# A transformer block on eight cores: one block's squares summed on VectorE, the heads' norm reordered, the residual in halves, and the steps placed anew

## The chip, the cores and the metric

The kernel runs on 8 cores of one Trainium2 chip, with one launch. Each core computes 128 of the 1024 tokens; the cores don't exchange anything. The metric is the device time of the slowest core in microseconds. The profile is of one execution, and its page is that of the slowest core, core 4.

## The reference

One layer of a diffusion backbone: adaLN modulation, RMSNorm, one input projection, windowed attention with context keys beside bidirectional gated linear attention (GLA), an output projection and a SwiGLU FFN. What matters here:

```python
ada = silu(c) @ w_ada + b_ada;   sh1, sc1, gt1, sh2, sc2, gt2 = split(ada, 6)
h = modulate(rmsnorm(x, g_pre_mix), sh1, sc1)            # and the same for ctx with c_ctx
q, k, v, gq, gk, gv, gg, zf, zb = split_columns(h @ w_in)
...
gla_lat = rmsnorm(o_f + flip(o_b), g_gla_norm) * silu(gg)  # the norm is over each head's 64 values
y = concatenate([attn_lat, gla_lat]) @ w_out
x = x + gt1 * rmsnorm(y, g_post_mix)
x = x + gt2 * rmsnorm(swiglu(modulate(rmsnorm(x, g_pre_ffn), sh2, sc2)), g_post_ffn)
```

All is fp32. x is (1, 1024, 1024), ctx (1, 256, 1024), w_ada (1024, 6144), the FFN is 2816 wide.

## The kernel before

Tokens come in blocks of 128, feature-major, [128, 8, 128] per block. A core has ten slots for them: OWN (1), PREV (0) and NEXT (2), the two context blocks CTX0 (3) and CTX1 (4), and five far ones (5 to 9), which only feed the states of the GLA. NEAR is the first five in the order OWN, PREV, NEXT, CTX0, CTX1.

Every engine runs its own list of steps strictly in order, with semaphores between the engines. The lists come from one table. `schedule()` (L652) gives each step a place by `WHEN` (first place, distance); sorted, this is TensorE's list, `STEPS`. For ScalarE (ACT), VectorE (DVE) and GpSimd (POOL), `steps_of(engine)` (L770) adds an offset per kind (`WHEN["ACT stat"]`) and one per step (`MOVED`), and sorts again. The places are numbers for sorting; no engine waits for a time. Entries of `MOVED` for 'PE' have no effect, since TensorE reads `STEPS` alone. SyncE issues the loads in the order of the list `LOADS` (L751) on one queue; a load whose place is still in use waits, and so do all behind it. The second part of adaLN's weights is loaded by ScalarE ("ada load").

The start, on TensorE, in order: keep warm "start" (products of zeros), ada 0, ada 1, gates stack, ada turn 0, ada 2, stat OWN, ada turn 1, ada 3, ada turn 2, ada 4, ada turn 3, stat PREV, ada 5, ada turns 4 and 5, ada 6, stat NEXT, ada turn 6, ada 7, keep warm "first norm", ada turn 7, proj q0, proj kv for OWN, PREV and NEXT, stat CTX0. An fp32 product takes two passes, so the trace counts two rows for each product written.

- ada u (L1208 in `strips`): 16 rows over a chunk of w_ada, 1.05 MB. ScalarE copies the rows to `acc` (L1574); the copy of ada u + 2 waits for ada turn u. The turn (L1250) waits for the copy.
- gates stack (L1345 to L1347) needs the identity (0.13 MB) and gates2 (0.07 MB). ScalarE copies (L1587, L1588), VectorE makes six small operations (L1948, L1950, L1952, twice each). Keep warm "first norm" waits for the last of them.
- stat s, the statistic of an RMSNorm: ScalarE squares the block (L1609); for slots in `BY_PE` TensorE sums the squares with eight products with ones (L1259), otherwise VectorE adds over the eight feature tiles ("square", L1851) and TensorE makes one product (L1264). ScalarE makes the root (L1623, L1625), VectorE scales the block (L1858).
- mod (L1863, L1866) ends adaLN's first part, from ada turn 7. VectorE then makes the low halves of kv's weights (L1888) and half of h (L1876); proj q0 (L1277) is the first projection and waits for h.

The end of the mixing: TensorE's list is wo 0, inter 0 (L1461), state 9 1, mix turn 1 (L1473), inter 1, wo 2, mix turn 2, wo 1, wo 3, keep warm "mixed" (L1201), h2 turn (L1502), keep warm "second norm", f in (L1516). `gla out` g normalises four heads: ScalarE squares, VectorE sums (L2127), ScalarE makes the root, VectorE multiplies by the root (L2130) and by the gate (L2134). inter 1 waits for `gla_taken`, the product that reads the accumulator. `post mix` on VectorE scales y (L2150), adds it to x (L2153) and makes the diagonal of the FFN's norm (L2155); on ScalarE it squares both (L1778, L1782).

In the FFN, each of 33 weight pieces of 1.05 MB is split in a high half (ScalarE, L1807) and a low one (VectorE, L2171), and a step of TensorE is 12 products of 512 columns ("f in", L1516, or "f down", L1543).

## Time and profile before

| | |
|---|---|
| time, median of 3 runs | 396.19 us (395.4 to 396.22) |
| the profiled execution's own time | 395.71 us |
| its span, core 4 (all cores: 389.8 to 393.9) | 393.9 us |
| TensorE busy (matmul) | 364.7 us, 93% |
| VectorE, ScalarE, GpSimd busy | 231.6 (59%), 208.5 (53%), 32.9 (8%) |
| chain that ended last | TensorE 89%, DMA 3%, VectorE 3%, issue 2%, ScalarE 1% |
| DMA | 86.13 MB, mean 219 GB/s |

The granted clock row of the page shows TensorE's clock in tenths of 2.4 GHz for 40 slices of 9.85 us. The times of the timeline are microseconds from the start of the span. A line's number is that of the kernel before.

### The profile page before, as it was taken

What the parts mean: (1) busy time and instruction counts of PE and PEld (TensorE: products, weight loads), DVE (VectorE), ACT (ScalarE), POOL (GpSimd) and SP (SyncE); (2) the same over time, 40 slices, a digit from 0 to 9 for tenths busy, and PEclk for the clock granted to TensorE, in tenths of its full rate; (3) what the DMA queues carried; (4) which work ended last, traced back from release to release, by engine and by line L of the source; (5) the groups of instructions that cost most, each with busy time, mean ns of one, the idle gap of its engine ahead of it and who ended that gap; (6) DMA issues with size and microseconds to landing.
All of it is one profiled execution on the core that took longest, in us unless ns stands there. A gap on an engine that the chain in (4) does not pass through costs nothing.

```text
span 393.9 us, 6461 instructions; the slowest of 8 cores (389.8 to 393.9 us)
## 1 busy us (share of the span) xinstructions
PE 364.7 (93%) x2546; PEld 303.7 (77%) x2546; DVE 231.6 (59%) x351; ACT 208.5 (53%) x353; POOL 32.9 (8%) x86
## 2 busy tenths in 40 slices
PE   8399697999999999998899899997999999999993
PEld 6167496699888988887788678985888888888872
DVE  0005677642323245798867377436749888788873
ACT  2123576423473233777784532324588777677562
POOL 1000002971100000000113100000000000000000
PEclk9759989699999999999899999998999999999999
DMA  7999999963683236668700502219899999999501
GB/s 186 313 347 305 294 296 275 291 223 116 250 270 108 106 108 221 209 226 290 247 0 2 213 2 76 88 41 310 328 327 334 343 340 349 341 339 349 227 0 53
DMA packets 13625, 86.13 MB, mean 219 GB/s; under 512 B 1907, under 2 KB 2171, under 8 KB 4124
## 3 DMA queue, kind: packets, MB, share of 16 engines
q1 hardware_dynamic: 11284, 68.95, 53.1%
...
q14 instruction: 9, 0.07, 0.1%
...
## 4 chain that ended last, share of the span: by engine, by line
PE 89%; DMA 3%; DVE 3%; issue 2%; ACT 1%; SPq 0%; DVEq 0%; ACTq 0%
PE ps L1287 27%; PE ps L1516 16%; PE ps L1543 8%; PE ps L1208 6%; PE ps L1277 4%; DMA ada_mem<-in_w_ada 3%; PE ps L1490 3%; PE ps L1201 3%; PE ps L1337 2%; PE ps L1259 2%; PE ps L1234 1%; PE ps L1402 1%; PE ps L1330 1%; PE ps L1250 1%; PE ps L1451 1%
## 5 line engine op out<-in xcount | busy, mean ns | idle before, releaser
L1287 PE MATMUL ps<-arena_r 128*128 128x256 f32 (+1 forms) x840 | 113.6, 293 | 0.0
L1287 PEld LDWEIGHTS ps<-arena_r 128*128 128x128 f32 x840 | 108.0, 194 | 3.6 <-issue 2.9
L2171 DVE TENSOR_TENSOR arena_r<-arena,att_r 128x2048 fp32r<-128x2048 f32 x17 | 38.6, 2284 | 2.3 <-ACT att_r L1807 2.3
L2171 DVE TENSOR_TENSOR arena_r<-arena,ada_mem_r 128x2048 fp32r<-128x2048 f32 x16 | 36.1, 2284 | 1.4 <-ACT ada_mem_r L1807 1.4
L1858 DVE TENSOR_TENSOR arena<-arena,rms 128x1024 f32<-128x1024 f32 x10 | 12.2, 1223 | 40.5 <-ACT rms L1625 40.5
L1516 PE MATMUL ps<-arena_r,gla_mem_r 128*128 128x512 f32 x88 | 34.7, 395 | 0.0
L1807 ACT ACTIVATE att_r<-arena 128x2048 fp32r<-128x2048 f32 x17 | 32.4, 1913 | 3.2 <-PE ps L1543 2.3
L1807 ACT ACTIVATE ada_mem_r<-arena 128x2048 fp32r<-128x2048 f32 x16 | 30.5, 1911 | 2.4 <-PE ps L1543 2.4
L1516 PE MATMUL ps<-ada_mem_r,gla_mem_r 128*128 128x512 f32 x88 | 28.2, 402 | 0.0
L1516 PE MATMUL ps<-att_r,gla_mem_r 128*128 128x512 f32 x88 | 28.1, 400 | 0.0
L1208 PE MATMUL ps<-ada_mem,scol 128*32 128x256 f32 x320 | 23.1, 410 | 5.3 <-DMA ada_mem<-in_w_ada 5.3
L1888 DVE TENSOR_TENSOR arena_r<-arena,arena_r 128x1024 fp32r<-128x1024 f32 (+1 forms) x18 | 21.9, 1255 | 4.7 <-ACT arena_r L1649 4.7
L1277 PE MATMUL ps<-arena,G 128*128 128x256 f32 x80 | 19.9, 406 | 3.9 <-DVE G L1876 3.9
L1649 ACT ACTIVATE arena_r<-arena 128x1024 fp32r<-128x1024 f32 (+1 forms) x18 | 18.4, 1074 | 7.1 <-PE ps L1287 4.8
L1277 PEld LDWEIGHTS ps<-arena,G 128*128 128x128 f32 x80 | 16.0, 204 | 6.4 <-DVE G L1876 4.0
L1516 PEld LDWEIGHTS ps<-arena_r,gla_mem_r 128*128 128x128 f32 x88 | 16.5, 188 | 3.8
L1208 PEld LDWEIGHTS ps<-ada_mem,scol 128*32 128x32 f32 x320 | 8.7, 114 | 13.6 <-DMA ada_mem<-in_w_ada 6.2
L1516 PEld LDWEIGHTS ps<-att_r,gla_mem_r 128*128 128x128 f32 x88 | 16.3, 188 | 3.5
L1516 PEld LDWEIGHTS ps<-ada_mem_r,gla_mem_r 128*128 128x128 f32 x88 | 16.1, 188 | 3.5
L1676 ACT ACTIVATE gla_mem<-ps 128x256 f32<-128x256 f32 x18 | 6.8, 380 | 21.1 <-PE ps L1287 20.7
L1543 PE MATMUL ps<-arena_r,gla_mem_r 128*128 128x512 f32 x44 | 17.4, 394 | 0.0
L1543 PE MATMUL ps<-att_r,gla_mem_r 128*128 128x512 f32 x48 | 15.1, 396 | 0.9 <-DVE gla_mem_r L2179 0.9
...
## 6 DMA issues: line engine op xcount, KB each, us to landing
...
```

The lines of the kernel that those rows point to most:

```text
L1201: pe.matmul(own_ps[:, 0:NARROW], a, b, start=True, stop=True)
L1208: mm = pe.matmul(out[j * STRIP:(j + 1) * STRIP, :], scol[:, k, shift:shift + STRIP], tile[:, k, :], start=(n == 0), stop=(n == KT // STRIP ...
L1277: mm = pe.matmul(ps[:, p % 2, 0:n], h_own[:, k, :], place(UNIT_PLACE[u], n, arena)[:, k, :], start=(k == 0), stop=(k == KT - 1))
L1287: mm = pe.matmul(ps[:, p % 2, 0:n], x[:, b, k, :], w[:, k, :], start=(m == 0), stop=(m == 3 * KT - 1))
L1490: mm = pe.matmul(ps[:, 2 + n, :], mixT[:, x, k, :], w[:, t, n * 512:(n + 1) * 512], start=(k == 0 and i == 0), stop=(k == KT - 1 and i == 2))
L1516: mm = pe.matmul(ps[:, j % 2, :], x[:, t, :], w[:, k, :], start=(t == 0 and m == 0), stop=(t == KT - 1 and m == 2))
L1543: mm = pe.matmul(ps[:, 4 + n, :], aT[:, j % 4, x, t, :], w[:, t, n * 512:(n + 1) * 512], start=(j == 0 and t == 0 and m == 0), stop=(j == ...
L1649: act.activation(high_of(u)[:, 4 * k:4 * k + 4, :], place(UNIT_PLACE[u], WIDTH[u], arena)[:, 4 * k:4 * k + 4, :], ACT.Copy).then_inc(w_hi. ...
L1807: act.activation(f_high[F_HIGH[unit]], f_raw[F_PLACE[unit]], ACT.Copy).then_inc(f_hi.sem, 1)
L1858: dve.tensor_tensor(x, x, rms[:, n % 2, :].unsqueeze(1).broadcast_to([P, KT, P]), ALU.mult).then_inc(normed.sem, 1)
L1888: dve.tensor_tensor(low, raw, high_of(u)[:, 4 * k:4 * k + 4, :].bitcast(F32), ALU.subtract).then_inc(w_lo.sem, 1)
L2171: dve.tensor_tensor(f_low[F_PLACE[unit]], f_raw[F_PLACE[unit]], f_high[F_HIGH[unit]].bitcast(F32), ALU.subtract).then_inc(f_lo.sem, 1)
```

## The change

- `BY_PE` loses NEXT. The squares of NEXT are summed by VectorE (the step "square" of NEXT on VectorE, so far empty) and one product of TensorE, as those of the context and far blocks are.
- The heads' norm (`gla_out` on VectorE) multiplies by the gate first, from the accumulator, and by the root second. `gla_taken` is signalled by the first of the two, which no longer needs the root.
- The residual (`post_mix`) is added in two halves, each squared by ScalarE when it is ready; VectorE adds the two sums (a new small addition) before the root.
- Keep-warm products: start 15 to 17, first norm 6 to 8, mixed 14 to 13, second norm 6 to 5.
- `LOADS` begins with the columns, x PREV, ada 0, ada 2, the identity, x OWN, ada 1, gates2, x NEXT, ada 3, 4, 5, then sink, gain, ada 6 and 7, kv, q0, bias, x CTX0, post mix, rope, x CTX1 and the rest of the constants. Before: columns, ada 2, ada 0, ada 1, sink, identity, x OWN, x PREV, gates2, x NEXT, ada 3, 4, gain, ada 5, 6, 7, kv, bias, q0, x CTX0, rest of the constants, post mix, x CTX1, rope. Later, x 7 and gg1 change places.
- The numbers of `WHEN` and `MOVED` change. Sorted, TensorE's list is the same up to proj gq; then logit 4 goes ahead of proj gv0 OWN, score 1 and suf PREV ahead of proj gv0 CTX1, suf NEXT ahead of proj gg0, state NEXT 1 ahead of turn 6, own sums behind ada row 21. The other engines' lists in the start:

```
ScalarE before: ada 0, square OWN, ada 1, square PREV, square NEXT, stat OWN, ada 2, gates stack, ada 3, ada 4, ada 5, stat PREV, ada 6, stat NEXT, ada 7, split kv
ScalarE after:  ada 0, ada 1, square OWN, square PREV, gates stack, stat OWN, square NEXT, ada 2, ada 3, ada 4, stat PREV, ada 5, ada 6, ada 7, stat NEXT, split kv
VectorE before: stat OWN, gates stack, stat PREV, stat NEXT, mod, split low kv, h OWN
VectorE after:  stat OWN, stat PREV, gates stack, square NEXT, stat NEXT, mod, split low kv, h OWN
```

Further on, ScalarE copies kv of NEXT ahead of the root of stat CTX0, splits wo3 ahead of mix turn 1, and makes the first FFN split ahead of mix turn 2; VectorE makes gla out 0 ahead of state 9 1. In the FFN a few splits go ahead of the turn or product that they stood behind; at its end VectorE makes f act 10 ahead of the last low half.

```diff
-BY_PE = [OWN, PREV, NEXT]
+BY_PE = [OWN, PREV]
-KEEP_WARM = {"start": 15, "first norm": 6, "mixed": 14, "second norm": 6}
+KEEP_WARM = {"start": 17, "first norm": 8, "mixed": 13, "second norm": 5}
...
 LOADS = [
-    ("constant", "cols"), ("ada", 2), ("ada", 0), ("ada", 1), ("constant", "sink"), ("constant", "identity"),
-    ("x", OWN), ("x", PREV), ("constant", "gates2"), ("x", NEXT), ("ada", 3), ("ada", 4),
-    ("constant", "gain"), ("ada", 5), ("ada", 6), ("ada", 7), ("unit", "kv"), ("constant", "bias"),
+    ("constant", "cols"), ("x", PREV), ("ada", 0), ("ada", 2), ("constant", "identity"), ("x", OWN),
+    ("ada", 1), ("constant", "gates2"), ("x", NEXT), ("ada", 3), ("ada", 4), ("ada", 5),
+    ("constant", "sink"), ("constant", "gain"), ("ada", 6), ("ada", 7), ("unit", "kv"), ("unit", "q0"),
...
         def ffn_turn(j):
...
-                pe.wait_ge(x2_ready.sem, 1)
+                pe.wait_ge(x2_ready.sem, 2)
...
         def post_mix():        # ScalarE
...
-            act.wait_ge(x2_ready.sem, 1)
-            act.activation(scrap, x_own[:, :], ACT.Square, accum_out=stats[:, 2:3]).then_inc(x2_root.sem, 1)
-            act.wait_ge(x2_root.sem, 1)
+            for n in range(2):
+                act.wait_ge(x2_ready.sem, n + 1)
+                half = slice(n * D // 2, (n + 1) * D // 2)
+                act.activation(scrap[:, half], x_own[:, half], ACT.Square, accum_out=stats[:, 2 + 4 * n:3 + 4 * n]).then_inc(y_squared.sem, 1)
+            act.wait_ge(y_summed.sem, 2)
             root(stats[:, 2:3], stats[:, 3:4], D).then_inc(x2_root.sem, 1)
...
         def gla_out(g):        # VectorE
...
-            dve.wait_ge(gla_root.sem, gla_root.at(g))
-            m = mix[:, 512 + g * 256:512 + (g + 1) * 256]
-            dve.tensor_tensor(m.rearrange("p (h d) -> p h d", d=HEAD), own_ps[:, cut].rearrange("p (h d) -> p h d", d=HEAD),
-                              gss[:, 1, heads].unsqueeze(2).broadcast_to([P, 4, HEAD]), ALU.mult).then_inc(gla_taken.sem, 1)
-            dve.wait_ge(gla_taken.sem, gla_taken.at(g))
-            dve.wait_ge(gated.sem, 1)
-            dve.tensor_tensor(m, m, gg_own[:, cut], ALU.mult).then_inc(gla_mixed.sem, 1)
+            m = mix[:, 512 + g * 256:512 + (g + 1) * 256]
+            dve.wait_ge(gated.sem, 1)
+            dve.tensor_tensor(m, own_ps[:, cut], gg_own[:, cut], ALU.mult).then_inc(gla_taken.sem, 1)
+            dve.wait_ge(gla_taken.sem, gla_taken.at(g))
+            dve.wait_ge(gla_root.sem, gla_root.at(g))
+            m = m.rearrange("p (h d) -> p h d", d=HEAD)
+            dve.tensor_tensor(m, m, gss[:, 1, heads].unsqueeze(2).broadcast_to([P, 4, HEAD]), ALU.mult).then_inc(gla_mixed.sem, 1)
...
         def post_mix():        # VectorE
...
-            dve.scalar_tensor_tensor(x_own[:, :], work[:, :], stats[:, 1:2], x_own[:, :], ALU.mult, ALU.add).then_inc(x2_ready.sem, 1)
-            dve.wait_ge(x2_root.sem, 2)
+            for n in range(2):
+                half = slice(n * D // 2, (n + 1) * D // 2)
+                dve.scalar_tensor_tensor(x_own[:, half], work[:, half], stats[:, 1:2], x_own[:, half], ALU.mult, ALU.add).then_inc(x2_ready.sem, 1)
+            dve.wait_ge(y_squared.sem, 4)
+            dve.tensor_tensor(stats[:, 2:3], stats[:, 2:3], stats[:, 6:7], ALU.add).then_inc(y_summed.sem, 1)
+            dve.wait_ge(x2_root.sem, 1)
             dve.tensor_scalar(diag, ident, stats[:, 3:4], None, ALU.mult).then_inc(diag_ready.sem, 1)
```

## Rows read from the trace of the kernel before

**Rows 1.** The page: busy time of the engines, and the granted clock in 40 slices.
```profile
PE 364.7 (93%) x2546; PEld 303.7 (77%) x2546; DVE 231.6 (59%) x351; ACT 208.5 (53%) x353; POOL 32.9 (8%) x86
...
PEclk9759989699999999999899999998999999999999
```

**Rows 2.** The chain of waits, 0 to 55 us: start, length, what.
```profile
15.71 1.93 PE ps L1208 x16
...
40.98 2.79 PE ps L1201 x12
```

**Rows 3.** Timeline, 0 to 72 us: start, length, instructions, idling before and what ended it.
```profile
19.98 2.00 PE L1345 MATMUL ps<-gla_mem 33*102 33x512 f32 x2 [2.33 <-issue]
...
26.42 2.82 PE L1259 MATMUL ps<-arena,con 128*128 128x128 f32 x16
...
29.95 0.37 ACT L1574 ACTIVATE acc<-ps 128x256 f32<-128x256 f32 x1
...
31.22 0.68 DVE L1948 TENSOR_TENSOR gla_mem<-ps,gla_mem_r 102x512 f32<-102x512 f32 x1
...
32.52 2.03 PE L1259 MATMUL ps<-arena,con 128*128 128x128 f32 x16
...
33.97 0.49 DVE L1952 SCALAR_TENSOR_TENSOR gla_mem_r<-gla_mem,con,gla_mem_r 102x256 fp32r<-102x256 f32 x1
...
35.90 0.36 ACT L1623 ACTIVATE rms<-ps,epsb 128x128 f32<-128x128 f32 x1
...
36.63 1.23 DVE L1858 TENSOR_TENSOR arena<-arena,rms 128x1024 f32<-128x1024 f32 x1 [2.17 <-ACT rms L1625]
...
37.59 2.05 PE L1259 MATMUL ps<-arena,con 128*128 128x128 f32 x16
...
44.58 2.36 DVE L1888 TENSOR_TENSOR arena_r<-arena,arena_r 128x1024 fp32r<-128x1024 f32 x2
...
48.02 5.41 PE L1277 MATMUL ps<-arena,G 128*128 128x256 f32 x16 [3.91 <-DVE G L1876]
...
62.12 3.62 PE L1277 MATMUL ps<-arena,G 128*128 128x256 f32 x16
```

**Rows 4.** Stretches: busy us (rows) of PE, PEld, DVE, ACT, POOL, clock, DMA share, GB/s.
```profile
15.00:20.00 5.00, 1.96 (x17) 0.65 (x17) 0.00 (x0) 1.66 (x3) 0.60 (x3) 0.50 1.03 339
...
50.00:55.00 5.00, 5.00 (x27) 4.38 (x26) 2.63 (x6) 5.00 (x10) 0.00 (x0) 0.80 1.00 283
```

**Rows 5.** VectorE's sum and TensorE's product behind it: ns shortest/median/longest, whole span.
```profile
L1851 DVE TENSOR_REDUCE ssum<-arena x7: 1945/2009/2051, 56.5 to 181.7; 128x128 f32<-128x1024 f32 x7
...
L1264 PE MATMUL ps<-ssum,con x14: 272/274/582, 61.9 to 189.0; 128*128 128x128 f32 x14
```

**Rows 6.** Timeline, 258 to 302 us, from the heads' norm to the FFN.
```profile
269.63 0.43 DVE L2134 TENSOR_TENSOR mix<-mix,gg_own 128x256 f32<-128x256 f32 x1
...
270.78 2.08 PE L1461 MATMUL ps<-att 128*128 128x256 f32 x4 [0.22 <-DVE att L2119]
...
276.19 0.44 PE L1473 MATMUL ps<-con,mix 128*128 128x128 f32 x2
...
278.89 4.49 DVE L2171 TENSOR_TENSOR arena_r<-arena,att_r 128x2048 fp32r<-128x2048 f32 x2 [1.38 <-ACT att_r L1807]
...
283.30 0.68 DVE L2150 TENSOR_TENSOR gla_mem<-ps,G 128x512 f32<-128x512 f32 x1
...
284.71 1.28 DVE L2153 SCALAR_TENSOR_TENSOR att<-gla_mem,stats,att 128x1024 f32<-128x1024 f32 x1
...
286.03 1.06 ACT L1782 ACTIVATE gla_mem<-att 128x1024 f32<-128x1024 f32 x1 [1.42 <-DVE att L2153]
...
287.78 0.29 DVE L2155 TENSOR_SCALAR gla_mem<-con,stats 128x128 f32<-128x128 f32 x1 [1.78 <-ACT stats L1625]
...
290.01 2.76 PE L1201 MATMUL ps<-con 128*128 128x256 f32 x12
...
291.44 0.69 DVE L2167 TENSOR_TENSOR gla_mem_r<-gla_mem,gla_mem_r 128x512 fp32r<-128x512 f32 x1 [0.76 <-ACT gla_mem_r L1790]
```

More of the change, by code:

```diff
@@ L206 @@
     "ACT state": -0.01,
-    "ACT own sums": 0.27,
-    "ACT own turn": 0.41,
+    "ACT own sums": 0.47,
+    "ACT own turn": 0.44,
     "ACT mix turn": 0.21,
     "ACT f split": 0.69,
-    "ACT f act": -1.5,
+    "ACT f act": -1.59,
     "ACT f turn": 0.23,
@@ L219 @@
     "DVE k split": 0.3,
-    "DVE q split": 5.34,
-    "DVE score": 0.02,
+    "DVE q split": 6.07,
+    "DVE score": -0.06,
     "DVE turn": -0.06,
     "DVE z": -0.12,
-    "DVE logit": 0.03,
+    "DVE logit": 0.05,
     "DVE suf": 0.13,
@@ L251 @@
     "ada first": (-158.63, 7.38),
-    "ada turn": (-147.04, 6.38),
+    "ada turn": (-146.48, 6.38),
     "square first": (-151.84, 14.52),
-    "stat first": (-141.91, 14.83),
+    "stat first": (-141.93, 14.83),
     "warm": (-106.2, 1.3),
-    "gates stack": (-149.4, 1.03),
+    "gates stack": (-149.4, 0.65),
     "mod": -108.63,
-    "split kv": (-45.62, 0.5),
-    "split low kv": (-44.08, 1.0),
-    "h 0": (-43.95, 1.04),
-    "h hi 0": (-40.81, 2.35),
+    "split kv": (-45.72, 0.51),
+    "split low kv": (-61.59, 1.6),
+    "h 0": (-43.86, 1.04),
+    "h hi 0": (-40.81, 2.6),
     "h lo 0": (-34.72, 1.06),
-    "h 1": (-17.51, 0.45),
-    "h hi 1": -12.49,
+    "h 1": (-19.64, 0.45),
+    "h hi 1": -12.98,
     "h lo 1": (-10.22, 2.29),
@@ L281 @@
     "k turn": (9.8, 1.22),
[L282 removed]
+    "q rope": (5.16, 0.87),
     "q split": (6.74, 1.43),
[L284 removed]
+    "q turn": (12.31, 1.18),
     "score": 15.72,
@@ L287 @@
     "weigh": (17.5, 0.99),
-    "attended": (24.68, 0.41),
-    "mix turn": (27.29, 1.81),
+    "attended": (24.68, 0.01),
+    "mix turn": (27.29, 2.3),
     "z near": (8.44, 0.76),
-    "logit near": (9.53, 0.89),
-    "suf outside": (16.94, 0.36),
+    "logit near": (9.55, 0.82),
+    "suf outside": (16.75, 0.13),
     "suf context": (21.1, 1.32),
     "state near 0": (18.82, 2.62),
-    "state near 1": (20.08, 2.78),
-    "own sums": (26.41, 1.54),
+    "state near 1": (20.08, 2.76),
+    "own sums": (26.9, 1.37),
     "own scale": (28.1, 1.1),
-    "own turn": (28.87, 0.69),
+    "own turn": (28.83, 1.05),
     "own spread": (29.56, 0.98),
     "own inner": (30.46, 0.99),
-    "own values": 33.94,
+    "own values": 33.87,
     "gate": (39.2, 1.13),
-    "weights": (33.07, 0.56),
+    "weights": (33.07, 0.5),
     "square": (19.93, 1.0),
-    "stat": (20.99, 1.01),
+    "stat": (21.0, 1.01),
     "h": (22.47, 0.87),
@@ L330 @@
     "split gv0 far": (25.62, 0.01),
-    "split low gv0 far": (27.37, 0.01),
+    "split low gv0 far": (27.37, 0.15),
     "split gv1 far": (29.8, 0.63),
@@ L395 @@
     ('ACT', 'gate'): -9.906,
-    ('ACT', 'gates stack'): 7.59,
+    ('ACT', 'gates stack'): 7.44,
     ('ACT', 'h hi', 1): 16.94,
@@ L466 @@
     ('ACT', 'weights'): -0.02,
-    ('DVE', 'ada row', 10): 0.03,
-    ('DVE', 'ada row', 11): 0.19,
+    ('DVE', 'ada row', 10): 0.053,
+    ('DVE', 'ada row', 11): 0.29,
     ('DVE', 'ada row', 13): -0.6,
@@ L473 @@
     ('DVE', 'ada row', 8): -0.47,
-    ('DVE', 'ada row', 9): -0.273,
+    ('DVE', 'ada row', 9): 0.147,
     ('DVE', 'ada', 10): 0.077,
@@ L495 @@
     ('DVE', 'gate'): -10.54,
-    ('DVE', 'gates stack'): 23.79,
+    ('DVE', 'gates stack'): 23.803,
     ('DVE', 'gla out', 0): 0.98,
@@ L505 @@
     ('DVE', 'logit', 2): 0.04,
+    ('DVE', 'logit', 3): 0.123,
     ('DVE', 'logit', 4): 2.586,
@@ L522 @@
     ('DVE', 'score', 4): 0.06,
+    ('DVE', 'score', 5): 0.133,
     ('DVE', 'score', 7): 0.1,
@@ L525 @@
     ('DVE', 'split low', 'gv0 far'): -0.973,
-    ('DVE', 'split low', 'gv0'): -4.03,
+    ('DVE', 'split low', 'gv0'): -2.47,
     ('DVE', 'split low', 'gv1 far'): -0.373,
@@ L554 @@
     ('PE', 'ada row', 13): -0.26,
-    ('PE', 'ada row', 14): 1.19,
+    ('PE', 'ada row', 14): -0.66,
     ('PE', 'ada row', 15): -0.04,
@@ L582 @@
     ('PE', 'f in', 9, 0): -2.05,
-    ('PE', 'gates stack'): -0.9,
+    ('PE', 'gates stack'): -9.19,
     ('PE', 'h2 turn'): 46.81,
-    ('PE', 'inter', 0): -0.48,
-    ('PE', 'inter', 1): 0.053,
+    ('PE', 'inter', 0): -0.75,
+    ('PE', 'inter', 1): 1.013,
     ('PE', 'k turn', 1): -0.56,
-    ('PE', 'k turn', 2): 0.3,
+    ('PE', 'k turn', 2): -0.927,
     ('PE', 'k turn', 3): -0.46,
-    ('PE', 'k turn', 4): -0.81,
-    ('PE', 'keep warm', 'first norm'): -8.167,
+    ('PE', 'k turn', 4): -0.19,
+    ('PE', 'keep warm', 'first norm'): 3.823,
     ('PE', 'keep warm', 'mixed'): -5.673,
```

222 lines of the change are left out of this document (120 added, 102 removed).

## The prediction, made before the change was run

> **What bounds the kernel now.** I read four views in this order. The page says that TensorE is busy 93% of the span and that most of its clock row stands at 9 [rows 1]: work put on TensorE, and every wait in front of it, costs time, while work taken off the other engines is worth nothing by itself. The chain of waits, cut to the first 55 us, shows where that isn't the whole story: the chain enters TensorE with the second adaLN chunk (ada 1) at 15.71, and stays there up to the keep-warm matmuls before the last turn (40.98) [rows 2]. The timeline of this start gives the order in detail [rows 3]: the gates' matmuls from 19.98 (their weights are the last thing to land), three statistics (L1259) at 26.42, 32.52 and 37.59, the first projection at 48.02 after 3.91 us of idling behind VectorE. The table by stretches gives what the DMA moves there, 0.34 MB/us, and the granted clock: 0.50, so 1.2 GHz, from 15 us on, and 0.80 as the mean of 50 to 55 [rows 4]. The timeline of the change from mixing to FFN shows the last long stretch that waits on other engines [rows 6]. In the FFN behind it TensorE runs back to back, and VectorE's and ScalarE's splits go on beside it.
>
> **Part 1, the start: the loads.** Ahead of ada 1 and with it, SyncE's queue holds now the columns (0.04 MB) and three chunks of 1.05 MB, 3.2 MB. After the change it holds x PREV, ada 0, ada 2, the identity, x OWN and ada 1: 4.4 MB, so 1.2 MB more. At 0.34 MB/us that is 3.5 us, at the 0.30 that 3.2 MB by 15.7 us imply with a late start nearly 4; I take 3.7, so ada 1 lands near 19.4. Ada 0 has 0.5 MB less ahead of it and lands some 1.5 us earlier, which buys nothing, since ada 1 is next in TensorE's order and the gates come behind it. Gates2 stands at the same place in bytes (4.4 MB), near 19.7. So TensorE begins ada 1 at 19.5 instead of the gates at 19.98, and the gates at 21.4: 1.4 us later, at 1.2 GHz. The clock rose to 2.4 GHz some 8 us after the gates' start (inside the statistic at 26.42, 2.82 us long where the same 16 matmuls take 2.03 at the full clock) [rows 3]; if it rises at the same moment, the debt is ada 1's own work, 0.9 us at the full clock: the first statistic ends near 30.1 instead of 29.2. The two more start products (four passes) lie under the wait for ada 0: nothing, or up to 0.8 us where they end after it, and then under the wait for ada 1.
>
> **Part 2, the start: ScalarE's new order.** The copy of ada 2's rows stood at 29.95. It is now behind the first root (L1623 and L1625, 0.7 us from 35.90 on) and the third block's square (L1609; 1.06, as long as L1782, which has its size [rows 6]). The root starts at 30.2, the square at 30.9, the copy ends at 32.35. TensorE's ada turn 2 wants it at 31.45: a stall of 0.95 us [rows 3]. The second statistic then begins near 34.5 instead of 32.52 and ends at 36.4. Its root now stands before the copy of ada 5: it ends at 37.2.
>
> **Part 3, the start: the third block's squares over VectorE.** Removed from TensorE: 16 passes, 1.9 of the 2.05 us [rows 3]. Added: a sum on VectorE (L1851), 2.0 us in the trace for the later blocks, with one small statistic of 0.35 us behind it [rows 5]. The sum is the first thing that TensorE's third statistic waits for, and VectorE does it after two others. VectorE's order was stat OWN, gates stack, stat PREV, stat NEXT. The gates' six instructions filled 31.22 to 34.46, while VectorE had nothing else to do [rows 3]. The new order is stat OWN, stat PREV, gates stack, square NEXT, stat NEXT. VectorE idles until 37.2, scales PREV (1.23, to 38.4), does the gates (3.24, to 41.65) and sums (2.0, to 43.65). TensorE, with ada 5, two turns and ada 6 done at 39.5, stands for 4.2 us and begins the third statistic at 43.7 instead of 37.59: 6.1 us late. Queued behind that wait on TensorE: ada turn 6, ada 7, the keep-warm matmuls, ada turn 7, and so mod, the low half of kv's weights (2.36 us at 44.58 [rows 3]), h and the first projection; none of it is reached otherwise. The loads issued after ada 2 and ada 3 start 1 to 2 us later and are still there in time. The sum of the start: +6.1, less 1.65 (2.0 less 0.35) for the statistic, plus 0.9 for four more keep-warm passes (12 took 2.79 [rows 2]): +5.35.
>
> Of VectorE's sum the Trainium skill has a rule too: "VectorE: DVE Perf Modes", section "The perf-mode tier table (the rule you actually need)", says that tensor_reduce has only the one-element mode, that of an fp32 tensor_tensor. By it 1024 elements would take what L1858 takes, 1.23 us, and the start's sum would be 0.8 us smaller; the trace doesn't agree, its seven sums take 1.95 to 2.05, and I go by those.
>
> **Part 4, the clock.** A new idle stretch of 4.2 us is about as long as the 3.91 us that end at 48.02, after which the 16 matmuls at 48.02 took 5.41 us; the same 16 took 3.62 at 62.12 [rows 3]. That is 1.8 us lost to 1.2 GHz. TensorE did some 24 us of work without a gap before the old stretch and will have done 20 before the new one. Bounds: 0 (the gap falls so that the clock holds) to 2.7. I take 1.8, since the gap is so near in length; the old stretch keeps its own loss. Start: +7.1. The bounds of the start are +3.3 (no later landing, no stall on the copy, no clock loss: then only gates and sum after PREV's scaling, 41.7 instead of 37.6, less 1.65, plus 0.9) and +8.5 (2.7 of clock, a landing 0.5 later).
>
> **Part 5, 50 to 260 us.** In ScalarE's order the root of stat CTX0 goes behind two copies of kv (0.3 us in a stretch where VectorE is full): +0.2. The other exchanges (score 1 and suf 0 ahead of one projection, logit 4, own sums, rope on GpSimd, the loads of x and gg1) hand TensorE work that is ready: 0, and from -0.8 to +0.8 as a bound, an estimate: TensorE idles 29 us in all (393.9 less 364.7 [rows 1]), most of them in the first 70. The cover is the projections, 3 us each.
>
> **Part 6, the heads' norm.** The product with the gate now runs while ScalarE makes the root, and the product with the root comes last: of two products of 0.43 us behind the root one is left, -0.43; VectorE no longer does state 9 first, -0.25. So mix turn 1 comes 0.65 earlier, but inter 1 waits for the states (at 270.78) [rows 6], so only 0.1 is left of it. For the second half of the heads the norm binds: inter 1, then VectorE's low half of wo3, then the norm, and mix turn 2 comes at 275.7 instead of 276.19: -0.5 [rows 6], if inter 1 (2.08 us at 1.2 GHz, an estimated 1.04 at 2.4) runs at the full clock or wo 2 keeps up; else -0.1. ScalarE's first FFN split now comes before mix turn 2, so VectorE's two low halves, which ended at 283.38 [rows 6] and held L2150 back to 283.30, end near 282.5. From there -0.7.
>
> **Part 7, the residual by halves.** Was 1.28 (L2153), 1.06 and 0.19 for square and its reading, root, diag, 284.71 to 288.07 [rows 6]. Halves overlap: product and sum by halves 0.68 each (L2150's size), two squares of 0.6 and 0.1 to 0.2 for each reading, a small add of 0.15: 3.25 instead of 3.36 us, -0.1. The two fewer passes of mixed keep-warm (0.43) would end at 287.4 and no longer decide much; h2 turn begins at 287.4 instead of 288.12. The last keep-warm row ends just behind the first FFN operand (292.13): two passes fewer are worth 0.3 of their 0.46. Parts 6 and 7: -1.05, bounds -0.2 and -2.9 (with the clock kept high over inter 1 and wo 2, 1.5 more, and all of the 0.43).
>
> **Part 8, FFN.** A low half (2.25 us each [rows 6]) goes ahead of some products with silu and turns. Each such product has a whole half of "f in", 2.8 us, until TensorE wants it, and VectorE had waited before those splits: 0, bound +0.4.
>
> **Sum.** +7.1 + 0.2 - 1.05 = +6.3 on the profiled execution's own 395.71 us (span 393.9 and 1.8 around it): 402.0. That execution lies 0.5 below the median of 396.19. I forecast 402.2.
>
> **Rivals.** (a) The start costs less: ada 1 isn't missed and the clock holds, but the order on VectorE still binds: +3.3 + 0.2 - 1.05, 398.4. For it: landings are worked out only from bytes; against: 3.9 us of idling cost clock on every core. (b) Dearer: the clock falls twice and longer, and CTX0's statistic meets a full VectorE: +8.5 + 0.8 - 0.4, 404.8. (c) Faster: at the heads' norm the clock no longer falls. Inter 1 at 1.04 us and wo 2 at its full-clock time, with parts 6 and 7 at their bound, give -2.9; that decides the sign if TensorE waits for the third statistic until 41.0 at the latest and keeps its clock (41.0 is 3.4 late, less 1.65, plus 0.9 and 0.2, is 2.9), which needs the gates' block to be over before PREV's scaling: then the sum ends at 40.4 and all comes to -0.7, 395.4. Against it: engines work strictly in order, and the gates stand behind PREV's root. (d) The third statistic is late, but the projections behind it catch up because something else than TensorE (a landing) sets 50 to 80 us: 396.5. Against: after 20 us the chain of waits enters no DMA again, and loads of this stage are issued when TensorE frees their place, so they shift with it.
>
> **How the numbers follow.** The forecast has 0.64, (a) 0.14, (b) 0.08, (c) 0.09, (d) 0.05. Slower, the first three, 0.86; within 0.2% (some 0.8 us, about what a measurement can tell from no change), (d), 0.05; faster, (c), 0.09; (c)'s own time lies at the very edge of that bound. The range, 398.0 to 405.2, takes in (a) and (b) and leaves (c) and (d) out.
>
> **What would show it.** In the changed trace: ada 1's row near 19.5 and no gates' row before 21; VectorE's L1948 to L1952 behind the second L1858; a TensorE wait of about 4 us ended by L1851, before the third statistic near 43.7; the first projection at 54 to 56 instead of 48.02, with stages behind it shifted evenly by 6 to 8 us; mix turn 2 and L2150 0.5 to 0.8 nearer to the end of wo 0. I'm wrong if the gates' block runs before 36 us, if ada 1 lands before 17, or if the shift shrinks between 60 and 260 us.

## The result, and the profile after

| | before | after |
|---|---|---|
| time, median of 4 runs each, taken together | 395.79 us (395.27 to 396.22) | 403.65 us (402.83 to 405.35) |
| profiled execution, own time | 395.71 us | 402.83 us |
| its span, slowest core | 393.9 us (core 4) | 400.7 us (core 5) |

The changed kernel is slower: ratio 1.0203, 95% interval 1.0159 to 1.0247, so 8.0 us (6.3 to 9.8). The forecast was 402.2.

To see where it went, I read four marks off TensorE's timeline on each of the eight cores: the start of the gates' products, of the third statistic, of proj q0 and of inter 0; then h2 turn, the first "f in" and the end. The table gives the median over the cores, for the experiments too. "Between" is third statistic to proj q0. In many executions of the experiments some cores were granted a clock of 0.81 over more than 100 us of the middle and took some 17 us longer; the last column is the median time of the executions without such cores, with their number ("none" where there was none), and the column "q0 to inter 0" leaves such cores out.

The experiments ran on four chips, and the kernel before, run beside them, had times of its own: 397.7 (one) beside e1, e2, e3 and e5; a median of 396.5 (8) beside e4, e7, e8 and e9; 396.6 (10) beside e11, e12 and e13; 397.9 (5) beside the last one, e14. Times of different rows can therefore differ by 1 to 2 us for no reason of the kernel; the marks and the ratios say more.

| kernel | gates | third stat | proj q0 | between | q0 to inter 0 | inter 0 to h2 turn | to f in | time |
|---|---|---|---|---|---|---|---|---|
| before | 19.35 | 37.48 | 47.91 | 10.44 | 215.62 | 21.68 | 4.29 | 395.79 (4) |
| after | 20.91 | 43.96 | 56.80 | 12.79 | 216.18 | 21.03 | 3.96 | 403.65 (4) |
| e4_loads | 19.95 | 42.98 | 55.70 | 12.73 | 216.16 | 20.39 | 3.96 | 403.0 (3) |
| e1_gates_first | 21.38 | 41.25 | 51.17 | 9.71 | 215.59 | 21.13 | 3.96 | 399.2 (2) |
| e2_sum_first | 21.09 | 39.89 | 49.98 | 10.09 | 215.06 | 21.23 | 3.96 | none |
| e12_three_back | 19.71 | 38.97 | 49.50 | 10.09 | 216.00 | 21.09 | 3.96 | 396.6 (5) |
| e5_filled | 21.20 | 44.00 | 53.73 | 9.73 | 215.85 | 21.13 | 3.96 | 401.7 (3) |
| e3_by_pe | 21.55 | 40.47 | 51.77 | 11.30 | 215.77 | 21.08 | 3.96 | none |
| e8_wo3_behind | 21.29 | 44.15 | 56.66 | 12.70 | 215.54 | 21.07 | 3.96 | 403.5 (1) |
| e7_code_only | 19.53 | 37.95 | 48.66 | 10.43 | 215.78 | 21.13 | 4.20 | 397.0 (3) |
| e9_one_choice | 19.61 | 37.98 | 48.48 | 10.14 | 216.01 | 21.70 | 4.29 | 397.2 (6) |
| e13_guard | 20.05 | 38.36 | 46.96 | 8.68 | 217.70 | 21.69 | 4.29 | none |
| e11_best | 19.80 | 37.49 | 47.16 | 9.83 | 215.96 | 21.05 | 4.06 | 393.9 (1) |

The whole loss is in the start: proj q0 is 8.9 us later. The middle is 0.6 longer, mixing end and turn together 1.0 shorter, the FFN the same (101.44 us for 101.49).

The page of the changed kernel, against [rows 1]: TensorE is 2.5 us busier although it does ten passes less, and the fifth slice of the clock row, 40 to 50 us, stands at 6 where it was 9. Both come of the low clock.

```profile
PE 367.2 (92%) x2536; PEld 304.5 (76%) x2536; DVE 233.3 (58%) x354; ACT 207.5 (52%) x355; POOL 30.6 (8%) x86
...
PEclk9859689879999999999999999999899999999998
```

The timeline of the start (core 5; start, length, engine, line, tiles, idling before and what ended it), against [rows 3]. Lines of the changed kernel: L1230 ada, L1367 gates, L1281 statistic by TensorE, L1286 the short one, L1272 turn, L1223 keep warm, L1299 projection; L1882 scaling, L1972 to L1976 gates on VectorE, L1875 the sum.

```profile
19.38 1.93 PE L1230 MATMUL ps<-ada_mem,scol 128*32 128x256 f32 x16 [7.20 <-DMA ada_mem<-in_w_ada]
21.24 2.03 PE L1367 MATMUL ps<-gla_mem 33*102 33x512 f32 x2
...
31.58 1.04 ACT L1631 ACTIVATE arena<-arena 128x1024 f32<-128x1024 f32 x1
...
32.94 0.61 PE L1272 MATMUL ps<-con,acc 128*128 128x2 f32 x4 [0.74 <-ACT acc L1596]
...
34.95 2.03 PE L1281 MATMUL ps<-arena,con 128*128 128x128 f32 x16
...
37.42 0.31 ACT L1647 ACTIVATE rms<-rms 128x128 f32<-128x128 f32 x1
...
37.76 1.23 DVE L1882 TENSOR_TENSOR arena<-arena,rms 128x1024 f32<-128x1024 f32 x1 [4.83 <-ACT rms L1647]
...
38.91 0.68 DVE L1972 TENSOR_TENSOR gla_mem<-ps,gla_mem_r 102x512 f32<-102x512 f32 x1
...
41.65 0.48 DVE L1976 SCALAR_TENSOR_TENSOR gla_mem_r<-gla_mem,con,gla_mem_r 102x256 fp32r<-102x256 f32 x1
...
42.05 1.89 DVE L1875 TENSOR_REDUCE ssum<-arena 128x128 f32<-128x1024 f32 x1
...
44.09 0.77 PE L1286 MATMUL ps<-ssum,con 128*128 128x128 f32 x2 [4.00 <-DVE ssum L1875]
...
44.65 0.85 PE L1272 MATMUL ps<-con,acc 128*128 128x2 f32 x4
...
45.44 1.93 PE L1230 MATMUL ps<-arena,scol 128*32 128x256 f32 x16
...
47.30 5.30 PE L1223 MATMUL ps<-con 128*128 128x256 f32 x16
...
53.41 2.36 DVE L1912 TENSOR_TENSOR arena_r<-arena,arena_r 128x1024 fp32r<-128x1024 f32 x2
...
56.85 5.41 PE L1299 MATMUL ps<-arena,G 128*128 128x256 f32 x16 [3.91 <-DVE G L1900]
```

Read it from the wait of 4.00 us upward: TensorE waits for the sum; the sum began when the gates' six instructions ended; those began when PREV was scaled; and that waited for the root at 37.42. Four things in a row, and VectorE had been idle for 4.8 us before them. The table by stretches shows the price behind the wait (stretch, busy us of the five engines, granted clock, DMA share, GB/s):

```profile
40.00:44.00 4.00, 0.09 (x4) 0.00 (x0) 3.84 (x6) 0.39 (x1) 0.00 (x0) 0.96 1.03 305
44.00:48.00 4.00, 3.91 (x24) 2.56 (x25) 0.00 (x0) 0.57 (x2) 0.00 (x0) 0.50 0.96 239
48.00:53.00 5.00, 4.94 (x20) 4.08 (x18) 1.25 (x2) 2.28 (x4) 0.00 (x0) 0.75 1.00 243
```

The clock holds until TensorE resumes (0.96 over 40 to 44 us) and then stands at 0.50 (1.2 GHz) for all of the next 4 us and half of the 5 behind them. The chain of waits (start, length, what) now runs through VectorE:

```profile
37.76 1.23 DVE arena L1882
...
42.14 1.82 DVE ssum L1875
```

### The profile page after: what moved, and what is told of

Read it like the earlier page. It is cut to its first block, busy times and chain, and to the rows that moved or that the text cites. A ratio compares the mean times of both kernels' runs of the same rounds, so it can differ in the third digit from the quotient of the medians.

```text
span 400.7 us, 6447 instructions; the slowest of 8 cores (396.9 to 400.7 us)
## 1 busy us (share of the span) xinstructions
PE 367.2 (92%) x2536; PEld 304.5 (76%) x2536; DVE 233.3 (58%) x354; ACT 207.5 (52%) x355; POOL 30.6 (8%) x86
## 4 chain that ended last, share of the span: by engine, by line
PE 82%; DMA 8%; DVE 4%; ACT 3%; issue 1%; SPq 1%; DVEq 0%; ACTq 0%
PE ps L1309 27%; PE ps L1538 15%; PE ps L1565 8%; PE ps L1230 5%; DMA ada_mem<-in_w_ada 4%; PE ps L1223 3%; PE ps L1299 3%; PE ps L1512 3%; DMA arena<-in_w_gv 2%; PE ps L1359 2%; DMA arena<-in_w_wo 2%; PE ps L1281 1%; PE ps L1256 1%; PE ps L1352 1%; PE ps L1473 1%
## 5 line engine op out<-in xcount | busy, mean ns | idle before, releaser
L1882 DVE TENSOR_TENSOR arena<-arena,rms 128x1024 f32<-128x1024 f32 x10 | 12.2, 1221 | 44.4 <-ACT rms L1647 44.4
L1538 PE MATMUL ps<-arena_r,gla_mem_r 128*128 128x512 f32 x88 | 34.7, 394 | 0.0
L1230 PE MATMUL ps<-ada_mem,scol 128*32 128x256 f32 x320 | 23.1, 410 | 7.2 <-DMA ada_mem<-in_w_ada 7.2
L1538 PE MATMUL ps<-att_r,gla_mem_r 128*128 128x512 f32 x88 | 28.0, 399 | 0.0
L1299 PE MATMUL ps<-arena,G 128*128 128x256 f32 x80 | 19.9, 406 | 3.9 <-DVE G L1900 3.9
L1299 PEld LDWEIGHTS ps<-arena,G 128*128 128x128 f32 x80 | 16.1, 205 | 6.4 <-DVE G L1900 4.0
L1230 PEld LDWEIGHTS ps<-ada_mem,scol 128*32 128x32 f32 x320 | 8.7, 114 | 15.2 <-DMA ada_mem<-in_w_ada 7.7
L1944 DVE TENSOR_REDUCE mx<-ps 128x1 f32<-128x640 f32 x8 | 6.6, 822 | 19.4 <-PE ps L1343 19.4
L1875 DVE TENSOR_REDUCE ssum<-arena 128x128 f32<-128x1024 f32 x8 | 16.0, 1996 | 2.8 <-ACT arena L1631 2.7
```

What stands on the lines that cost most here:

```text
L1230: mm = pe.matmul(out[j * STRIP:(j + 1) * STRIP, :], scol[:, k, shift:shift + STRIP], tile[:, k, :], start=(n == 0), stop=(n == KT // STRIP ...
L1299: mm = pe.matmul(ps[:, p % 2, 0:n], h_own[:, k, :], place(UNIT_PLACE[u], n, arena)[:, k, :], start=(k == 0), stop=(k == KT - 1))
L1538: mm = pe.matmul(ps[:, j % 2, :], x[:, t, :], w[:, k, :], start=(t == 0 and m == 0), stop=(t == KT - 1 and m == 2))
L1875: dve.reduce_sum(ssum[:, n % 2, :], squares[:, b, :, :].rearrange("p k t -> p t k"), AX.X).then_inc(summed.sem, 1)
L1882: dve.tensor_tensor(x, x, rms[:, n % 2, :].unsqueeze(1).broadcast_to([P, KT, P]), ALU.mult).then_inc(normed.sem, 1)
```

## The experiments

Theory: the start costs some 7 us through a late landing, the order on VectorE and the clock, in that order of the forecast's terms. Rivals: the start itself, whatever its order, can't take the sum on VectorE; or the loss is in the loads.

**The gates ahead of PREV's scaling (e1_gates_first).**

```diff
-    ('DVE', 'gates stack'): 23.803,
+    ('DVE', 'gates stack'): 23.785,
```

> The changed kernel with one exchange in VectorE's list: gates stack ahead of the scaling of PREV, as before the change. My theory: the loss sits in VectorE's order. The gates then fill 32.9 to 36.2, PREV is scaled from 37.8 to 39.0, the sum ends at 40.9, and TensorE begins the third statistic at 41.0 instead of 44.1, after a wait of 1 us instead of 4, so that the clock holds too (3 us more). 6 us less than 403.65: 397.6. Rival, the loads: ada 1's later landing and what follows from it carry the loss; then TensorE is late anyway and no more than 1 to 2 us come back: 402.

The third statistic came at 41.25, 2.7 us earlier, and 0.9 us of waiting was left where 4.0 had been. On five cores the clock held, on three it fell; the timelines of core 4 and core 0:

```profile
40.46 0.46 PE L1286 MATMUL ps<-ssum,con 128*128 128x128 f32 x2 [0.92 <-DVE ssum L1875]
...
42.20 3.72 PE L1223 MATMUL ps<-con 128*128 128x256 f32 x16
...
41.42 0.77 PE L1286 MATMUL ps<-ssum,con 128*128 128x128 f32 x2 [0.91 <-DVE ssum L1875]
...
44.63 5.47 PE L1223 MATMUL ps<-con 128*128 128x256 f32 x16
```

The same wait costs nothing on one core and 3.2 us on the other (12.93 for 9.71 between). The time, 399.2, is 1.6 above the expected 397.6. The clock on three cores can be a part of that, since the slowest core counts; but the kernel before took 397.7 beside it, 1.9 more than in the first table, so the shares aren't shown. The rival (402, the loads) fell: the third statistic moved by 2.7 us with the loads as they were.

**And the sum ahead of it too (e2_sum_first).**

```diff
+    ('DVE', 'square', 2): -2.781,
```

> As e1_gates_first, with the sum of NEXT's squares also ahead of PREV's scaling. My theory: the sum ends at 38.1, before TensorE has done ada 6 at 40.1, so nothing waits: the third statistic at 40.2, and 0.8 us less than in e1_gates_first: 396.8. Rival, that the sum on VectorE is what costs: no gain over e1_gates_first.

The third statistic started at 39.89 with no wait, 1.36 earlier still, and the clock held on all eight cores (10.09 between, on each). It has no time in the table; the spans of cores 2 to 5, which count in its middle column, are 390.1 to 393.2 us, as before the change (389.8 to 393.9). The rival fell.

**The statistic by TensorE again (e3_by_pe).**

```diff
-BY_PE = [OWN, PREV]
+BY_PE = [OWN, PREV, NEXT]
```

> The changed kernel with NEXT's squares summed by TensorE again, lists and loads as in the changed kernel. My theory: the wait goes, the clock holds, but TensorE has 2.0 us for 0.35 again: third statistic at 40.1, and 1.65 us more than e2_sum_first, 398.5. Rival, that the way over VectorE costs in any order: e3 is the fastest of the three, under 397. Rival, the loads: 402, as e1_gates_first.

Third statistic at 40.47, between 11.30 on all cores, so proj q0 at 51.77: that is 5.0 earlier than after the change and 1.8 later than e2_sum_first, where VectorE keeps the sum (of these 1.8, 1.2 lie between the marks, and 0.46 is a later start of the gates in that execution). Undoing the choice cures most of the loss; placing the sum well cures more.

**The wait filled with work (e5_filled).** Eight products on another accumulator bank ahead of the wait: they add work, and take only the idling.

```diff
+            if s == NEXT:
+                for _ in range(8):
+                    pe.matmul(ps[:, 0, 0:NARROW], ident, con[:, 0:NARROW], start=True, stop=True)
```

> The changed kernel with eight products (16 passes, 3.7 us) into an unused bank right ahead of the third statistic on TensorE. They fill the wait for VectorE's sum and change no result. My theory of the clock: the third statistic still begins near 44.1, but ada 7 takes 1.0 instead of 1.9 and the 16 passes of keep warm 3.7 instead of 5.3: 3 us less, 400.6. Rival: the clock doesn't go by this wait, so the fall stays and the time is 403.6, or 1 more if the filling ends late.

```profile
45.09 0.49 PE L1289 MATMUL ps<-ssum,con 128*128 128x128 f32 x2 [0.30 <-DVE ssum L1878]
45.42 0.51 PE L1272 MATMUL ps<-con,acc 128*128 128x2 f32 x4
45.85 1.07 PE L1230 MATMUL ps<-arena,scol 128*32 128x256 f32 x16
46.85 3.72 PE L1223 MATMUL ps<-con 128*128 128x256 f32 x16
```

The third statistic stayed at 44.00 and proj q0 came 3.07 us earlier, with 9.73 between on every core. So the clock's part is 3.06 us (12.79 less 9.73), where the forecast took 1.8 and bounded it at 2.7. The time, 401.7, is 1.9 less than the changed kernel's and 1.1 above the expected 400.6; the kernel before was itself 1.9 slower beside it, so the 3.06 rest on the marks and not on the time.

**The loads (e4_loads).** The head of `LOADS` as before the change.

```diff
-    ("constant", "cols"), ("x", PREV), ("ada", 0), ("ada", 2), ("constant", "identity"), ("x", OWN), ...
+    ("constant", "cols"), ("ada", 2), ("ada", 0), ("ada", 1), ("constant", "sink"), ("constant", "identity"), ...
```

> The changed kernel with the order of its loads as before the change, so that table ada 1 comes three transfers into its queue again, and nothing else undone. Theory, from the forecast's first term: the gates' products start 1.2 to 1.5 us earlier (20.9 to about 19.6 us, median over the cores), everything of TensorE up to the third statistic follows by as much, the statistic itself starts at about 42.7 instead of 43.96 and the first projection at about 55.6 instead of 56.8; the clock falls as it did, since the wait for the sum stays 4 us. Time 402.4. Rival: the sum on VectorE is set by ScalarE's roots and squares, which wait for the slots and not for the table, and then the wait only grows: gates at 19.6 but statistic at 44 as before, time 403.6.

```profile
15.75 1.64 PE L1230 MATMUL ps<-ada_mem,scol 128*32 128x256 f32 x16 [2.43 <-DMA ada_mem<-in_w_ada]
20.41 2.00 PE L1367 MATMUL ps<-gla_mem 33*102 33x512 f32 x2 [3.02 <-DMA gla_mem<-in_gates]
...
43.51 0.76 PE L1286 MATMUL ps<-ssum,con 128*128 128x128 f32 x2 [4.01 <-DVE ssum L1875]
```

Ada 1 is back at 15.75, the gates are 0.96 earlier, the third statistic 0.98, proj q0 1.1; the time is 403.0, ratio to before 1.0149 (1.0109 to 1.0190). The wait stays 4.01: what is late only moves. The loads are 1.0 to 1.1 us of the 8.9.

**Three things undone together (e12_three_back).** e4's loads, e1's and e2's places; the third block's sum stays on VectorE, all else is as changed.

> The changed kernel with three things of its start undone together: the loads, the gates ahead of the scaling of PREV on VectorE, and the sum ahead of it too; the statistic of the third block stays with VectorE. Their effects, seen one at a time, were 1.0, 2.7 and 1.4 us of the third statistic's start. Theory (they add up): third statistic at 38.9, first projection at 48.9 or a little under, middle and end as in the changed kernel (216.2, 21.0, 3.96), time 395.5 to 396.5. Rival: the waits take each other's place, the third statistic stays near 39.9, and the time is 397 or more.

The third statistic at 38.97, where adding the single effects said 38.9; ratio to before 1.0001, interval 0.9982 to 1.0019. So the loss of 8 us is these three choices of order and what hangs on them. Seven cores have 10.09 between; core 0 has 13.00, behind a wait of 1.20 us for the last modulation table, at which its clock fell. A remainder of 1.5 us stands at the third statistic against before: 0.74 of it is the copy of ada 2 (the wait at 32.94 above; 0.73 in e4_loads too), 0.36 a later landing of the gates, 0.4 not assigned.

**The code at the end of the mixing alone (e7_code_only)**, on the kernel before: `gla_out`, `post_mix` and their waits, no list changed.

```diff
-            dve.tensor_tensor(m, m, gg_own[:, cut], ALU.mult).then_inc(gla_mixed.sem, 1)
+            dve.tensor_tensor(m, own_ps[:, cut], gg_own[:, cut], ALU.mult).then_inc(gla_taken.sem, 1)
...
+            for n in range(2):
+                half = slice(n * D // 2, (n + 1) * D // 2)
```

> The kernel before with the two changes of code at the end of the mixing alone: heads' norm with its root second, and residual and squares by halves. Lists, loads and statistic stay as before. Theory: start and middle stay as before (third statistic 37.5, first projection 47.9), the stretch from the first inter product to the turn of the second normed block shortens by 0.5 to 0.7 from 21.68, and from there to the FFN by 0.1 to 0.3 from 4.29; time 395.1. Rival: TensorE never waited for the norm in that order, so that stretch stays 21.7 and the time 395.8 or, with the added operations of the residual, 396.

Two rows of its timeline:

```profile
268.55 0.44 PE L1473 MATMUL ps<-con,mix 128*128 128x128 f32 x2 [2.02 <-DVE mix L2136]
269.22 1.13 PE L1461 MATMUL ps<-att 128*128 128x256 f32 x4 [0.23 <-DVE att L2121]
```

The end shortens by 0.55 and 0.09, as expected. The wait for mix turn 1 falls from 2.41 to 2.02, and inter 1 waits as little as before. From inter 0 to the first keep-warm product it is 15.09 instead of 15.63; from there to h2 turn 6.04, exactly as before. So the norm gives 0.54 and the residual by halves nothing up to h2 turn; the 0.09 behind it come with the two changes of code together. The time, 397.0, can't be told from before (1.0009, interval 0.9979 to 1.0040); in the profiled execution proj q0 was 0.75 late, though nothing of the start had been changed.

**ScalarE's rounding of wo3 behind mix turn 1 (e8_wo3_behind).**

```diff
-    ('ACT', 'split', 'wo3'): -1.833,
+    ('ACT', 'split', 'wo3'): -1.78,
```

> The changed kernel with one number of ScalarE's list set back: the rounding of wo3 comes behind its copy of mix turn 1 again. Theory: in the changed kernel that rounding waits for wo3 to land (0.41 us) and takes 2.00 us, and the copy that the mixed turn needs stands behind it, so that TensorE waits 0.8 us there; with the order set back the stretch from the first inter product to the turn of the second block falls from 21.03 to about 20.4 and the time to 403.0. Rival: the rounding is then late for wo 3, and the stretch stays or grows to 21.5.

My theory fell: the stretch stayed at 21.07 (20.2 to 22.4 over the cores), and TensorE's wait of 0.8 us, which I had put down to that rounding, is there as before. Three cores lie at 20.22 where four of e4_loads have 20.32, so the exchange is worth 0.1. The median hides three sorts of cores, and the table by stretches shows what they are: core 0, with 22.39, and core 1 of e4_loads, with 20.32, both behind the start of inter 1 (274.49 and 276.49):

```profile
275.00:277.00 2.00, 2.00 (x6) 1.56 (x5) 1.93 (x2) 1.37 (x3) 0.00 (x0) 0.50 0.94 270
277.00:279.00 2.00, 2.00 (x6) 1.52 (x6) 1.52 (x4) 1.18 (x3) 0.00 (x0) 0.50 0.97 274
```

```profile
277.00:279.00 2.00, 2.00 (x10) 1.53 (x10) 2.00 (x3) 0.38 (x1) 0.00 (x0) 1.00 0.95 287
279.00:281.00 2.00, 1.46 (x7) 0.84 (x5) 1.63 (x4) 1.06 (x3) 0.00 (x0) 1.00 1.04 311
```

Both had the same two waits ahead (1.78 and 0.8 us). On the one the clock then fell, on the other it didn't: 2.1 us.

**The sum on VectorE in the kernel before (e9_one_choice)**, right behind the gates.

```diff
-BY_PE = [OWN, PREV, NEXT]
+BY_PE = [OWN, PREV]
+    ('DVE', 'square', 2): -2.78,
```

> The kernel before with the squares of the third block summed on VectorE, and the sum placed right behind the gates, ahead of the scaling of PREV: two lines. Theory: VectorE is idle from 34.5 to 36.6 us there and the squares are done by 22.5, so the sum costs no wait; the third statistic starts at 37.6 as before and takes 0.4 instead of 2.05 us, the first projection starts 1.3 to 1.6 us earlier than 47.9 and the time is 394.4. So the idea itself gains, and the placing lost. Rival 1: the first projection is held by the weights kv and their rounding on ScalarE (42.54 to 44.54), and nothing is gained: 395.8. Rival 2: what is gained lets the clock fall in the longer wait ahead of it: first projection at 48.5, 396.5.

Four cores gained: 9.22 between for 10.44, 1.22 us. Four lost, with 11.05 to 13.55, and that is rival 2 at a place I hadn't named. The timelines of core 4 and of core 7:

```profile
37.40 0.49 PE L1265 MATMUL ps<-ssum,con 128*128 128x128 f32 x2
...
38.51 1.07 PE L1209 MATMUL ps<-arena,scol 128*32 128x256 f32 x16
...
46.63 6.31 PE L1278 MATMUL ps<-arena,G 128*128 128x256 f32 x16 [3.92 <-DVE G L1877]
...
41.67 1.93 PE L1209 MATMUL ps<-arena,scol 128*32 128x256 f32 x16 [1.74 <-DMA arena<-in_w_ada]
43.53 4.51 PE L1202 MATMUL ps<-con 128*128 128x256 f32 x12
```

TensorE's 1.9 us of statistic had covered the landing of the last modulation table. Without them it waits 1.52, 1.64 and 1.74 us there on three of the four, and the products behind run at the low clock. On the fourth (core 5, 11.05) the clock fell at the same place with a gap of only 0.2 us. Time 397.2, ratio 1.0018, interval 0.9985 to 1.0051: nothing gained. (The median between, 10.14, mixes both sorts.)

**Guarding that wait (e13_guard, and e11_best with the code of the end).** Three products ahead of the last table's wait, the six keep-warm products behind its turn; e11_best has also the norm and residual and one product less in each later group.

```diff
-    "warm": (-106.2, 1.3),
+    "warm": (-101.9, 1.3),
...
+            if u == 7:
+                pe.wait_ge(gates_ready.sem, 1)
+                for _ in range(3):
+                    pe.matmul(own_ps[:, 0:NARROW], ident, con[:, 0:NARROW], start=True, stop=True)
```

> e9_one_choice with the clock-keeping products placed anew alone: three ahead of the wait for the last modulation table, six behind its turn. It tells what of e11_best comes from the start. Theory: first projection 46.3 to 47.5 us on every core instead of 46.6 to 52.3, the rest as before the change (21.7 and 4.29), time 394.5. Rival: 395.8 as before.

> A version meant to beat both: the kernel before, with the sum of the third block on VectorE right behind the gates (as in e9_one_choice), three clock-keeping products ahead of the wait for the last modulation table, the six others behind its turn instead of ahead of it, one product fewer in each of the two later groups, and the code of the heads' norm and the residual from the changed kernel. In e9_one_choice three of eight cores lost 1.8 to 3.5 us of clock at that table. Theory: gates 19.6, third statistic 37.8 and first projection 46.3 to 47.5 us on all eight cores, with none over 48.5; inter to h2 21.1, from there to the FFN 3.96; time 393.5 to 394.5. Rival: the moved products delay what they stand ahead of, or the clock still falls in the wait for the scales, and the first projection stays at 47.9 and the time at 395.5.

The large losses are gone: 8.60 to 9.25 between in e13_guard, 8.61 to 10.51 in e11_best, where e9_one_choice had 9.22 to 13.55; proj q0 at 45.76 to 48.00, 46.01 to 48.91 and 46.63 to 52.30. Both expectations were missed at their edge: 48.00 for at most 47.5, and 48.91 for at most 48.5. What comes next is the landing of kv. Timelines of e11_best, cores 4 (ScalarE, then TensorE) and 2:

```profile
42.82 2.00 ACT L1654 ACTIVATE arena_r<-arena 128x1024 fp32r<-128x1024 f32 x2 [1.76 <-DMA arena<-in_w_kv]
...
47.43 5.41 PE L1282 MATMUL ps<-arena,G 128*128 128x256 f32 x16 [3.02 <-DVE G L1883]
...
46.01 3.72 PE L1282 MATMUL ps<-arena,G 128*128 128x256 f32 x16 [1.22 <-DVE G L1883]
...
283.12 2.05 PE L1507 MATMUL ps<-gla_mem,att 128*128 128x128 f32 x16 [0.18 <-DVE gla_mem L2166]
```

e11_best's marks are 0.75, 0.63 and 0.23 us better than before, 1.6 together, but its middle is 0.34 longer, and inter 0 begins at a median of 263.5 for 263.6 before. The start's gain is spent on the next landing, that of a chunk of the second part of adaLN's weights. TensorE's timeline of core 2, whose proj q0 came at 46.01:

```profile
64.58 1.07 PE L1209 MATMUL ps<-ada_mem,scol 128*32 128x256 f32 x16 [2.19 <-DMA ada_mem<-in_w_ada]
69.50 1.22 PE L1239 MATMUL ps<-acc,con 128*128 128x256 f32 x2 [3.85 <-DVE acc L2008]
```

The second line's product begins at a median of 69.65, and the same product of the kernel before at 69.80. The one time of e11_best is 393.94 us, where ten of the kernel before beside it have a median of 396.6 (396.11 to 397.68). The same kernel a second time:

> e11_best once more, word for word, because only one undisturbed run of it was had (393.94 us, beside 396.56 of the kernel before). Theory: the gain of 0.5 to 0.7% is real, time 393.5 to 394.5 where the kernel before has 396.2 to 396.6. Rival: that run was a fortunate one, the runs spread about 395.5 to 396, and the ratio's interval holds 1.

The repeat has no time that counts, so it decides nothing on the time; its marks agree (third statistic 38.05, proj q0 47.52, inter 0 to h2 turn 20.91, to f in 4.07). Its cores 4 to 7 have spans of 387.3 to 393.5 us, the longest 1.7 above e11_best's longest (391.8), so the 393.94 may have been a fortunate one. That this version beats the kernel before is not shown.

## Why the prediction came out as it did

The sign was right, and so was the chain of waits of the start, whose steps are in the trace; the price of the clock behind it was not. The size was 1.45 us short, and the start, at +8.9, lies above the bound that I gave for it, 8.5.

- **Part 1, loads.** Ada 1 at 19.38 for a forecast 19.4, gates at 21.24 for 21.4. The debt of 0.9 measured 1.0 to 1.1 by e4_loads.
- **Part 2.** The stall on the copy of ada 2: 0.74 for 0.95; second statistic at 34.95 for 34.5, root ending 37.7 for 37.2.
- **Part 3.** PREV scaled until 39.0 (38.4), gates until 42.1 (41.65), sum until 43.9 (43.65), statistic at 44.09 (43.7), 6.5 late over the cores (6.1). e1 and e2 show its two halves, 2.7 for the gates' place and 1.36 for the sum's. **The statistic's worth was mis-sized:** I took 1.65; e9_one_choice shows 1.22, since the short product still holds its slot for 0.58 us and the turn behind it takes 0.10 more. The keep-warm passes cost 0.86 at the full clock (3.72 less 2.86; I took 0.9). Not seen: 0.36 comes back because ScalarE's copy of ada 6 is long done when the wait ends (9.73 between in e5_filled, 10.09 in e12_three_back; from the statistic to the turn behind it 0.33 and 0.58).
- **Part 4, the clock: the term that failed.** "I take 1.8, since the gap is so near in length". The wait came out nearly as forecast, 4.00 us for 4.2, but its cost was 3.06. I had read the price off one row, 5.41 against 3.62, of a wait after which the first stretch still ran partly at 2.4 GHz ([rows 3]). The kernel before, core 4, right behind that wait:

```profile
48.00:49.00 1.00, 0.98 (x4) 0.83 (x5) 0.99 (x4) 0.94 (x1) 0.00 (x0) 0.77 0.93 229
49.00:50.00 1.00, 1.00 (x4) 0.81 (x3) 0.85 (x1) 1.00 (x4) 0.00 (x0) 0.50 1.00 177
```

The clock was full for half of the first microsecond, low from there to 52 us and full again behind it. Behind the new wait it stood at 0.50 from the first product on, and everything up to 50.5 us paid: 0.77, 0.85, 1.93 and 5.30 us for what took 0.49, 0.51, 1.07 and 3.72 in e5_filled. Equal waits don't have equal prices. The bound of 2.7 was too narrow for the same reason.
- **The sum of the start**, as measured: 6.5 less 1.2, plus 0.9, less 0.4, plus 3.1, is 8.9.
- **Part 5, the middle.** +0.56 measured for +0.2. Of the kernels with all eight cores in that column, six with the changed lists have medians of 215.54 to 216.18 and four with the old ones 215.62 to 216.01, while the cores of one execution differ by 3.8 (214.63 to 218.41 before): the difference lies within that, and neither number is shown.
- **Part 6, the norm.** Mix turn 1's wait fell from 2.41 to 1.78, by 0.63 (0.65 forecast), and inter 1's rose from 0.22 to 0.81, so 0.05 was left (0.1 forecast): right. It rose because VectorE does the states behind the norm. The gain of 0.7 expected by the end of wo 3 is 0.54 in e7_code_only and 0.2 in the changed kernel: there, inter 0 to the first keep-warm product takes 14.7 to 15.9 us by core, as the clock falls or holds. The forecast had one value for it; it is a spread.
- **Part 7, the residual.** "No longer decide much" was wrong of the keep-warm products: they alone set h2 turn. 28 rows take 6.04 us from their first to h2 turn on every core of before and of e7_code_only, and 26 rows 5.61 on every core of the changed kernel and of e4_loads. In e11_best, with 26 rows and 5.95, the diagonal binds for the first time and TensorE waits 0.18. So the halves by themselves brought 0, the two passes 0.43, and with the two of "second norm" (4.20 to 3.96) another 0.24; the remaining 0.09 (4.29 to 4.20) is that of e7_code_only. Parts 6 and 7 together: -0.98 for -1.05, by partly other ways.

These rows show it, against [rows 6] (end of the mixing, core 5; L2158 norm, L1495 mix turn, L1483 inter 1, L1223 keep warm, L2183 diagonal, L1524 h2 turn):

```profile
276.82 0.44 PE L1495 MATMUL ps<-con,mix 128*128 128x128 f32 x2 [1.78 <-DVE mix L2158]
...
278.07 1.13 PE L1483 MATMUL ps<-att 128*128 128x256 f32 x4 [0.81 <-DVE att L2143]
...
289.64 5.77 PE L1223 MATMUL ps<-con 128*128 128x256 f32 x26
...
294.35 0.28 DVE L2183 TENSOR_SCALAR gla_mem<-con,stats 128x128 f32<-128x128 f32 x1 [0.60 <-ACT stats L1647]
...
295.25 1.95 PE L1524 MATMUL ps<-gla_mem,att 128*128 128x128 f32 x16
```

The diagonal is done at 294.63; the keep-warm products end, and h2 turn begins, 0.6 later.

- **Part 8.** The FFN: 101.44 for 101.49, as forecast.
- **The rivals.** (a) fell: both its conditions, a painless landing and a clock that holds, are against the trace. (c) fell with the gates at 38.9 instead of before 36. (d) fell: the middle did not shrink. (b), the dearer start, was nearest in size, though the new wait brought one longer stretch at the low clock, not two. By its own sum (c) would be 395.2, not 395.4.
- **The sum on VectorE** was taken from the trace at 2.0 us; the new one took 1.89. The Trainium skill, "VectorE: DVE Perf Modes", section "The perf-mode tier table (the rule you actually need)", would have had it like L1882's 1.23 us. The eight sums of the changed kernel take 1.89 to 2.05, so the trace speaks against it again.
